# The first normalisation of a two-block transformer kernel, taken tile by tile as the modulation rows are summed

**Trace summary.** How to read it: one execution, slowest core, us unless ns; L and a number is a source line. 1 busy time by engine, 2 the same in 40 slices (tenths; PEclk the granted TensorE clock), 3 DMA queues, 4 the chain that set the end, 5 groups by cost and what they waited for, 6 DMA issues and landing times. The chain is left out here.

```text
span 3387.4 us, 51035 instructions
## 1 busy us (share of the span) xinstructions
PE 3329.7 (98%) x19808; PEld 2811.7 (83%) x19808; DVE 2267.5 (67%) x3615; ACT 1317.6 (39%) x2095; POOL 438.0 (13%) x329
## 2 busy tenths in 40 slices
PE   8999999999999999999999999999999999999999
PEld 7989877788888898987778888886888888788887
DVE  6877757658775677785765877657666525766642
ACT  5424344535333433334453523243443324443321
POOL 2000200222000300020022200121200011120002
PEclk9999999999999999999999999999999999999999
DMA  6463523113542345442201353321233332223332
GB/s 252 148 229 129 166 86 94 32 39 127 176 145 96 112 154 211 144 150 88 87 26 54 128 192 124 101 77 52 81 99 99 105 102 63 68 82 94 96 104 85
DMA packets 88629, 380.90 MB, mean 112 GB/s; under 512 B 9774, under 2 KB 10926, under 8 KB 77192
## 3 DMA queue, kind: packets, MB, share of 16 engines
q1 hardware_dynamic: 88456, 378.52, 33.5%
HBM read 376.36 MB, written 2.12 MB: 112 GB/s over the span
## 5 line engine op out<-in xcount | busy, mean ns | idle before, releaser
L2001 DVE TENSOR_TENSOR wL<-wR,wH 128x1024 fp32r<-128x1024 f32 (+2 forms) x160 | 207.9, 1299 | 195.4 <-ACT wH L1289 195.2
L1289 ACT ACTIVATE wH<-wR 128x1024 fp32r<-128x1024 f32 (+2 forms) x158 | 175.0, 1107 | 381.3 <-PE bank L3452 305.6
L3697 PE MATMUL bank<-hH,wH 128*128 128x512 f32 x640 | 271.6, 424 | 0.0
L3566 PE MATMUL bank<-gHc,wH 128*128 128x512 f32 x660 | 256.8, 389 | 0.0
L3567 PE MATMUL bank<-gHc,wL 128*128 128x512 f32 x660 | 256.8, 389 | 0.0
L3568 PE MATMUL bank<-gLc,wH 128*128 128x512 f32 x660 | 256.7, 389 | 0.0
L3699 PE MATMUL bank<-hL,wH 128*128 128x512 f32 x640 | 251.6, 393 | 0.0
L3539 PE MATMUL bank<-hH,wH 128*128 128x512 f32 x640 | 249.7, 390 | 1.2 <-DVE wL L2057 1.2
L3698 PE MATMUL bank<-hH,wL 128*128 128x512 f32 x640 | 250.5, 391 | 0.0
L3540 PE MATMUL bank<-hH,wL 128*128 128x512 f32 x640 | 249.4, 390 | 0.0
L3541 PE MATMUL bank<-hL,wH 128*128 128x512 f32 x640 | 249.0, 389 | 0.0
(11 more groups left out here) (567 smaller groups left out, 8683.0 us busy)
## 6 DMA issues: line engine op xcount, KB each, us to landing
RW<-in_ffn_wq SPq DMA_DIRECT2D x80, 1024.0 KB, 5.6
adaw<-in_ada_w SPq DMA_DIRECT2D x144, 512.0 KB, 4.4
wR<-in_w_up SPq DMA_DIRECT2D x88, 512.0 KB, 3.6
wR<-in_ffn_w SPq DMA_DIRECT2D x56, 704.0 KB, 4.1
wR<-in_w_mix SPq DMA_DIRECT2D x72, 512.0 KB, 3.6
wR<-in_w_down SPq DMA_DIRECT2D x32, 704.0 KB, 4.1
wR<-in_w_in SPq DMA_DIRECT2D x40, 512.0 KB, 3.6
ada<-in_ada_first SPq DMA_DIRECT2D x8, 1024.0 KB, 12.1
```

Of the source, the lines that this page charges most:

```text
L3566: pe.matmul(o, wh[:, k, :], gHc[:, k, c], start=k == 0, stop=False)
L3697: pe.matmul(o, wH[n][:, k, :], hH[:, k, :], start=k == 0, stop=False)
```

**Starting point.**

| what | value |
|---|---|
| median of 3 runs | 3390.84 us (3387.73 to 3391.24) |
| profiled execution | 3389.15 us, span 3387.4 us |
| PE busy | 3329.7 us (98%) |
| DVE busy | 2267.5 us (67%) |
| ACT busy | 1317.6 us (39%) |
| POOL busy | 438.0 us (13%) |
| granted TensorE clock, mean | 0.997 |

**Computes.**

```python
cond = jax.nn.silu(c)
for l in range(DEPTH):
    mod = (cond @ ada_w[l] + ada_b[l]).reshape(B, N_SUBLAYERS, 3, 1, D)
    h = adaln_pre(x, norm_g[l, 0], mod[:, 0, 0], mod[:, 0, 1])
    x = x + 0.5 * mod[:, 0, 2] * swiglu(h, ffn1_w13[l], ffn1_w2[l])
    ...

def adaln_pre(h, g, shift, scale):
    return rms_norm(h, g) * (1 + scale) + shift

def rms_norm(x, g):
    y = x * lax.rsqrt(jnp.mean(x * x, axis=-1, keepdims=True) + EPS)
    return y * g

def swiglu(h, w13, w2):
    a, b = jnp.split(h @ w13, 2, axis=-1)
    return (jax.nn.silu(a) * b) @ w2
```

**Modification.** Shift and scale rows are loaded in pairs of one tile each (the row array is reordered on the host), after the parameters and the first two weight units. VectorE forms the two dot products of a tile, adds the bias, normalises the tile over all 512 positions, and makes the low parts of even tiles; GpSimd makes those of odd tiles, from a full copy that ScalarE writes, and those of the weights of units 2 and 3. TensorE multiplies each tile by units 0 and 1 as it comes, by unit 2 from tile 2 and by unit 3 from tile 4, in full-width products in four banks. In VectorE's program part(c) is the dots, bias add and scale of tile c, low(n) the low part of unit n's weights, normed(k) the normalisation of tile k and normed_low(k) its low part. The warming products are gone, VectorE copies half of the turned x tiles, the squares are summed at full width, and the bias-table products and the loads of the first quads move. In the first feed-forward ScalarE takes the first group of quad weights before the first pair's high part.

```diff
 sync:
+            sp.dma_start(par[:, 0:C_END1], a["par1"][0]).then_inc(S.par_in, 16)
+            for i in range(2):
+                sp.dma_start(wR[i][:, 0:KT, :], a["ffn1_w13"][0, i]).then_inc(S.w_in[i], 16)
             def ada_part(c):
                 if c >= 4:
                     sp.wait_ge(S.ada0_in[c % 4], 16)
+                if c in (5, 6):
+                    sp.wait_ge(S.ada0_done, c - 4)
+                if c == 7:
+                    sp.wait_ge(S.x_turned, KT)
+                sp.dma_start(ada0[c][:, :, :], a["ada_first"][:, 2 * c:2 * c + 2]).then_inc(S.ada0_in[c % 4], 16)
...
+                if f == 0 and l == 0:
+                    for k in range(3):
+                        ada_part(k)
+                    unit(ubase + 2, w13[l, 2], KT, 0)
+                    ada_part(3)
+                    unit(ubase + 3, w13[l, 3], KT, 1)
+                    for k in range(4, KT):
+                        ada_part(k)
+                    sp.wait_ge(S.ada0_done, 3)
+                    pair(f, 0, wq, l)
                     sp.wait_ge(S.bias_sb, 1)
                     sp.dma_start(bias_dram, BROW[:, :]).then_inc(S.bias_out, 16)
                     sp.dma_start(cbias_dram, CROW[:, :]).then_inc(S.bias_out, 16)
                     sp.wait_ge(S.ada0_done, 4)
+                    pair(f, 1, wq, l)
                     sp.wait_ge(S.bias_out, 32)
+                    sp.wait_ge(S.ada0_done, 7)
                     sp.dma_start(SKEW[:, :, :], bass.AP(bias_dram.tensor, 0, [[1, P], [640, H], [1, T]])).then_inc(S.skew_in, 16)
                     sp.dma_start(CSKEW[:, :, :], bass.AP(cbias_dram.tensor, 0, [[1, P], [1056, H], [1, 896]])).then_inc(S.skew_in, 16)
+                    sp.wait_ge(S.h_pool, TT)
 scalar:
+            def first_norm():
+                for j in range(TT):
+                    k = 2 * j + 1
+                    act.wait_ge(S.x_turned, k + 1)
+                    act.activation(xT[:, k, :], bank[k][:, :], ACT.Copy).then_inc(S.x_copied, 1)
+                    if j < 2:
+                        first_squares(j)
+                for k in range(2, KT):
+                    if k < 4:
+                        first_high(k - 2)
+                    first_squares(k)
+                first_high(2)
+                act.wait_ge(S.ms, 1)
+                act.activation(rstd[:, :], bank[MS_BANK[0]][:, :], ACT.Ln, bias=eps, scale=1.0 / D).then_inc(S.ln, 2)
+                logs[0] += 2
+                act.wait_ge(S.ln, 2)
+                act.activation(rstd[:, :], rstd[:, :], ACT.Exp, scale=-0.5).then_inc(S.rstd, 2)
+                for k in range(KT):
+                    for e, c in enumerate(HALVES):
+                        act.wait_ge(S.hf, 2 * k + e + 1)
+                        act.activation(hH[:, k, c], HB[e][k // TT][:, k % TT, :], ACT.Identity,
+                                       bias=mod[:, k:k + 1]).then_inc(S.h_hi, 1)
+                    if k % 2:
+                        for e, c in enumerate(HALVES):
+                            act.activation(full_rows[k // 2][:, c], HB[e][k // TT][:, k % TT, :], ACT.Identity,
+                                           bias=mod[:, k:k + 1]).then_inc(S.h_full, 1)
+                    if k == 0:
+                        first_high(3, fourth)
+                    if k == 1:
+                        first_bias()
...
 vector:
-                for t in range(*ADA_PARTS[c]):
-                    mm = dots(ada0[t // KT][:, t % KT, :], mod[:, NMOD + t:NMOD + t + 1])
+                for j, t in enumerate((KT + c, c)):
+                    mm = dots(ada0[c][:, j, :], mod[:, NMOD + t:NMOD + t + 1])
                 mm.then_inc(S.ada0_done, 1)
...
+            def first_norm():
...
+                begin(0)
+                for k in range(0, KT, 2):
+                    dve.wait_ge(S.x_turned, k + 1)
+                    dve.tensor_copy(xT[:, k, :], bank[k][:, :]).then_inc(S.x_moved, 1)
                 dve.wait_ge(S.par_in, 16)
+                part(0)
+                low(0)
+                part(1)
+                low(1)
+                part(2)
+                normed(0)
+                normed(1)
+                for c in range(3, KT):
+                    if c % 2:
+                        normed_low(c - 3)
+                    part(c)
+                    normed(c - 1)
+                normed(KT - 1)
+                normed_low(KT - 2)
+                dve.tensor_tensor(shd[:, :], mod[:, TT:KT], mod[:, 0:TT], ALU.subtract).then_inc(S.t_d, 1)
+                dve.sem_inc(S.mod_set, 2)
 gpsimd:
+            def first_low():
...
+                def normed_low(k):
+                    pool.wait_ge(S.h_full, k + 1)
+                    pool.tensor_tensor(hL[:, k, :], full_rows[k // 2], hH[:, k, :].bitcast(F32), ALU.subtract).then_inc(S.h_pool, 1)
+                pool.wait_ge(S.w_lo, 2)
+                weights_low(2, ((0, KT, [w[:, 0:KT, :] for w in FIRST_W[2]]),))
+                normed_low(1)
+                weights_low(3, fourth)
+                for k in range(3, KT, 2):
+                    normed_low(k)
 tensor:
+            def first_four():
+                def part(u, k):
...
+                    pe.matmul(o, wh[:, j, :], hH[:, k, :], start=k == 0, stop=False)
+                    pe.matmul(o, wl[:, j, :], hH[:, k, :], start=False, stop=False)
+                    mm = pe.matmul(o, wh[:, j, :], hL[:, k, :], start=False, stop=k == KT - 1)
+                    if k == KT - 1:
+                        mm.then_inc(S.w_used, 1)
+                pe.wait_ge(S.w_lo, 2)
+                for k in range(KT):
+                    if k % 2:
+                        pe.wait_ge(S.h_pool, k // 2 + 1)
+                    else:
+                        pe.wait_ge(S.h_lo, 2 * k + 4)
+                    for u in range(2):
+                        part(u, k)
+                    if k == 2:
+                        pe.wait_ge(S.w_lo, 3)
+                        for r in range(2):
+                            part(2, r)
+                    if k >= 2:
+                        part(2, k)
+                    if k == 4:
+                        pe.wait_ge(S.w_lo, 4)
+                        pe.wait_ge(S.bias_sb, 1)
+                        for r in range(4):
+                            part(3, r)
+                for k in range(4, KT):
+                    part(3, k)
...
-                open_three(ubase, n, late, not start)
-                if between:
+                if start:
+                    first_four()
                     between()
-                pe.wait_ge(S.w_lo, at(S.w_lo, ubase + 4))
-                products_third(bank[3][:, :])
-                if between:
                     pe.wait_ge(S.bm_set, H)
+                else:
+                    open_three(ubase, n, late)
+                    pe.wait_ge(S.w_lo, at(S.w_lo, ubase + 4))
+                    products_third(bank[3][:, :])
...
             def layer1(l):
-                if l == 0:
-                    warm(24)
-                    pe.wait_ge(S.mod_set, at(S.mod_set, 2))
-                    warm(3)
```

More of the change, by code:

```diff
@@ L333 @@
 SUMS = slice(3 * P, 3 * P + TT)
-ADA_PARTS = tuple((2 * c, 2 * c + 2) for c in range(KT))
+FIRST_TILES = (26, 30, 34, 38, 8, 12)
 FIRST_COUNTS = {"w_in0": 688, "w_in1": 688, "w_hi": 86, "w_lo": 86, "w_used": 86, "sil": 4, "g_mul": 4, "g_hi": 44,
@@ L701, in build @@
         xin = place("xin", [P, TT, D], at=o_g + 13 * TB)
-        ada0 = [place(f"ada0{j}", [P, KT, D], at=at) for j, at in enumerate((o_g + 28 * TB, o_h))]
+        first_rows = [place(f"ada0{t}", [P, 2, D], at=o_g + t * TB) for t in FIRST_TILES]
+        ada0 = [first_rows[c] for c in (0, 1, 2, 3, 4, 0, 1, 5)]
         o_sq = o_misc - 4 * TB - 3 * TB
@@ L734, in build @@
         far = [pmv(f"far{i}", t, [P, KH, P], F32R) for i, t in enumerate((22, 25))]
+        spare = [pmv(f"spare{n}", 18 + 0.25 * i, [P, 1, P], F32R) for i, n in enumerate("HL")]
+        full_rows = [b[:, i, :] for b in (hf, xn) for i in range(2)]
+        fourth = ((0, 4, weights(8, 4)), (4, 7, weights(20, 3)), (7, 8, [w[:, :, :] for w in spare]))
+        FIRST_W = ((wH[0], wL[0]), (wH[1], wL[1]), third)
         sA, sB = (place(f"sum{i}", [P, 2 * TT, P], at=at) for i, at in enumerate((o_wr, o_wr + KH * WT)))
@@ L1084, in build @@
         S.ada0_in = S.ada_in
+        S.x_moved = S.c_z
+        S.mod0 = S.c_xu
+        S.h_pool = S.c_zc
+        S.h_full = S.c_pu
         bias_dram = nc.dram_tensor("bias_by_distance", (H, 640), F32, kind="Internal").ap()
@@ L1173, in ffn @@
                     sp.dma_start(cbias_dram, CROW[:, :]).then_inc(S.bias_out, 16)
-                unit(ubase + 2, w13[l, 2], KT, 0)
-                if start:
                     sp.wait_ge(S.ada0_done, 4)
[L1177 to L1181, removed]
+                    pair(f, 1, wq, l)
                     sp.wait_ge(S.bias_out, 32)
-                    sp.wait_ge(S.x_turned, KT)
+                    sp.wait_ge(S.ada0_done, 7)
```

(156 more changed lines are left out.)

25 lines of the change are left out of this document (3 added, 22 removed).

**Forecast.** It took the start, where TensorE waits for VectorE, as the bound: last tile at 56 to 57 us, then products of 4.7 and 3.6 us, 65 us against 71; 6 us gained, about 2 given back: 3386 us, range 3377 to 3393.

**Outcome.** New time over old: 1.0023, so close to no change.

The changed kernel takes 3396.36 us (median of 10 runs, 3395.08 to 3399.87) against 3388.71 us for the kernel before on the same chip (10 runs, 3387.60 to 3391.24): the ratio is 1.0023, 95% interval 1.0014 to 1.0031. It is slower by 7.7 us. The profiled executions have spans of 3393.3 and 3387.4 us, so 5.9 us of it can be read from the two traces; that of the changed kernel was taken of the fastest of its ten executions.

A forecast was written before the change was run, and what follows sets the result against it.

The forecast's parts named there:

- TensorE is full from 44 us on: After the start, TensorE issues about 45 wide products in 10 us, so time saved earlier should reach the end.
- VectorE's chain starts near 17.7 us: At the start, 1 MB of weights goes ahead of the modulation rows that landed at 15.15 us, adding 2.5 us.
- VectorE ends near 53 us: Dot products 19.7 us, normalisations 7.7, low halves 3.8, weight low parts 2.4, small adds about 3, less some overlap.
- The last tile at 56 to 57 us: After VectorE, ScalarE's copies and GpSimd's 1.8 us low part; then 21 products (4.7 us) and bias products (3.6 us).
- TensorE, fed tile by tile, may sit at the lower clock: During the start, clock 0.66 as at 20 to 30 us; with GpSimd stretching VectorE's work, about 2 us given back.
- The strongest way to a slower end: GpSimd stretching VectorE, the low clock and a late ScalarE together give 3399 us; slower by over 0.2% got chance 0.09.

**Why the kernel became slower, and where the prediction failed.**

The main cause is the hand-over from the first four units to the first chunk. TensorE's products after the last normalised tile used to cover what the other engines must make there: weights, bias copies (on GpSimd and ScalarE) and GpSimd's sums of activation blocks, beside which VectorE's own work is slowed. In the kernel before, the last tile was whole at 54.2 us and the first chunk began at 70.5 us without a wait, 16.3 us of cover; the bias copies that the chunk needs were ready 4.7 us ahead of it. The change moved products ahead of the last tile and made that tile late, 60.6 us; TensorE was free at 69.4 us, 8.8 us of cover. The work to be covered stayed, and the bias copies were ready 4.2 us after TensorE was free. From GpSimd's first instruction after the tiles to the second gated tile of the first chunk (VectorE's second product of a finished bank with its SiLU) it took 38.2 us before, where TensorE filled the time without a wait, and 37.2 us after, where TensorE waited 4.7 us. Five variants of the changed kernel that kept the block sums whole took 36.0 to 39.5 us for it, and one that cut them to a sixteenth 31.8 us. So the end of the start went with the last tile and the work behind it, and not with TensorE: 6.2 us late at that gated tile, 5.9 us in the span, 7.7 us in the medians. Cutting the block sums to a sixteenth, where ScalarE already makes its bias copies first, lowered the time by 6.1 us (4.5 to 7.5, since the kernel that it is compared with runs in two groups); with GpSimd taken out of the normalisation, its block sums ahead of its bias copies and ScalarE's bias copies ahead of its block-sum copy, only 2.3 us of the loss stayed.

Point by point:

- *TensorE is full from 44 us on, so what the start gives back reaches the end, unless the next stage waits.* This is the step that failed. TensorE being full said that nothing was late, not how little was in hand: the same stretch hid 12 us of GpSimd's block sums and two of VectorE's weight subtractions beside them that took 4.25 us instead of 1.8. The forecast ended its sum at TensorE's last product of the start, 65 us against 71, and put the waits behind it at nothing. The end of that sum was a gain, as forecast, but of 1.1 us instead of 6, and then TensorE waited 3.7 us for bias copies and 1.0 us for weights and lost 1.7 us to the lower clock.
- *VectorE's chain starts near 17.7 us.* It started at 18.10 us, 2.95 us later than before. The forecast gave the rows behind two weight units as the reason; that is half of it. VectorE now copies four of the turned x tiles first, which the forecast left out, and the last copy ended at 17.80 us, so the wait for the rows was 0.30 us. In the variant with the block sums first and in the one with the sums cut, the copies ended so late, near 18.4 and 18.2 us, that there was no wait for the rows at all. The number was right with some luck.
- *VectorE ends near 53 us.* It ended at 58.7 us. Sixteen dot products, sixteen normalisations and the low parts were counted rightly; six instructions beside GpSimd took 7.2 us more than their like (a two-column addition 2.18 us instead of 0.16). The forecast gave 2 us for this and for the clock together. With all low parts on VectorE, and nothing else changed, the last tile was whole at 57.2 us: giving GpSimd four tile low parts and two weight low parts cost 3.4 us and saved none.
- *The last tile at 56 to 57 us, then 21 products and the bias products.* The last tile came at 60.6 us. But it was not what TensorE waited for: from 52.6 us on, when the fifth tile came, TensorE ran 60 products back to back and took up the last tile at 61.6 us only, so its own backlog set the end of its four units at 66.4 us.
- *TensorE, fed tile by tile, may sit at the lower clock.* It did: granted 0.67 from 30 to 40 us, 0.83 from 40 to 50. That cost next to nothing, since TensorE still had to wait 1.7 us for the fifth tile at 52.6 us and its granted clock was 1.00 from 50 to 70 us. The 1.7 us after the wait at the first chunk lay on the path.
- *The strongest way to a slower end: the last tile at 66 us or later, and the first chunk's weights, no longer hidden, come late, 3399 us.* This is the nearest to what happened, at 3396.4 us, but with the last tile at 60.6 us, and with the bias copies, which it does not name, later than the weights (3.7 against 1.0 us). Slower by over 0.2% got a chance of 0.09, too small for a hand-over that had not been priced.

Another explanation, that ScalarE's order alone made the loss (its bias copies stand behind a block-sum copy that waits for GpSimd), does not hold: with the bias copies first the wait only moved, to 5.1 us for VectorE's weights, and the kernel took 3398.3 us. With GpSimd's sums ahead of its bias copies and nothing else changed, the wait stayed with the bias copies and grew to 4.2 us, because the sums then slowed VectorE's earlier weights; the kernel took 3395.4 us. Both reorderings together gained 3 us. A wait that changes its name under each single edit is a sign that several engines are late together.

What stays open: with low parts back on VectorE and both reorderings, 2.3 us of the loss stays (an interval from -0.7 to 5.4). The trace shows a wait of 2.5 us for the bias copies there, products at the 1.2 GHz level behind it, and VectorE's chain starting at 17.9 us instead of 15.2; none of these was tried by itself. The order of loads with the rows first was not tried either; while VectorE copies x tiles ahead of its chain, the wait that it could remove is 0.3 us (1.0 us in the variant with both reorderings). More cover by itself, with all else as it is, was not tried.

**What to carry to other kernels.**

When work is moved ahead of a point on the busiest engine, ask what was hidden behind it: write down the last input, the first use, and all that other engines make between the two, and compare that with the products left as cover. An engine that is idle 87% of the time is not free if each of its instructions holds up the one on the path; count the long instruction of the helper against the short ones it will meet. And where one edit moves a wait to another engine without a gain, make the edits together before the cause is named.

**What the runs showed of the hardware.**

VectorE instructions with two inputs in SBUF were held until the end of a GpSimd instruction that had begun before them and read SBUF, even short ones: the two-column addition, 0.16 us elsewhere, began at 28.15 us and ended at 30.33 us, GpSimd's 3.07 us subtraction at 30.30. Beside the last of GpSimd's block sums (3.38 us) and the sums of weights behind it (1.35 to 1.48 us each), four scaled subtractions of 256 columns took 6.91 us instead of 1.67. The Trainium skill, "SBUF — State Buffer", section "Who interferes with whom", says that the port pair which the two share is an exclusive lock and that issue order decides who blocks; among what contends it names a VectorE instruction with two SBUF inputs beside a GpSimd instruction that reads SBUF. The trace agrees, with these numbers.

GpSimd needed 2.40 us for a block sum of 1,024 elements per partition while VectorE was idle (at 57.22 us, in the kernel with the low parts back on VectorE and both reorderings), and VectorE 1.22 us for a subtraction of that size: a ratio of 1.97. The Trainium skill, "GPSIMD Engine Reference", section "3.1 Elementwise — side-by-side cycle accounting", gives 1.96 for an addition of 2,048 elements, and the trace agrees. What GpSimd's share of the normalisation cost was VectorE's time: 7.2 us in six instructions.

TensorE's lower clock showed in the products behind a wait, and not after every wait. After 3.7 us without a product at the first chunk of the changed kernel, two products came 0.34 and 0.32 us after the one ahead of them, the next seven 0.42 to 0.43 us, the 1.2 GHz level, one 0.34 us, and then 0.23 us again, the 2.4 GHz level. After 2.5 us (low parts on VectorE, both reorderings) the spacing was 0.43 us from the first product on; after 1.3 us (bias copies first, block sums cut) it was 0.33 us once and then 0.23 us.
